# The head of a hybrid decoder layer: casts, reciprocal roots and norms reordered on three engines, weight pieces in other staging slots, q's first piece in halves

### What does this kernel compute?

```python
h = rms_norm(x, norm_pre)
z = h @ w_in                      # 1024 x 3584: seven blocks of 512 columns
su, sv, sg, rq, rk, rv, rg = split(z)      # su, sv = gelu(...)
a_out = silu(sg) * spatial_gating(su, sv, sgu_w, sgu_b, sgu_ln)  # layer_norm(v), masked 128x128 mix
q, k = rotary(rq, pos), rotary(rk, pos) * RET_DK ** -0.5
o, s_final = retention(q, k, rv, s0)       # chunks of 128, carried state, 4 heads
o = (o - mean(o)) * rsqrt(var(o) + LN_EPS) * ret_gn
b_out = silu(rg) * o
mix = concat([a_out, b_out]) @ w_out       # 1024 x 1024
x = x + rms_norm(mix, norm_post)
x = x + sigmoid(x @ w_ple_gate) * (p @ w_ple_proj)
```

### Which lines change?

The first piece of q is loaded as two DMAs of one k row block each, cast by two ScalarE instructions, and its matmuls run over the four tiles for k = 0 and then for k = 1. The output and gate pieces go to other staging slots; gate pieces 1 and 2 are cast by VectorE, and `gate_free`, which guards the memory of slots 8 and 9, names the other output piece accordingly. On VectorE `vx(4)` and `gn(4)` move behind later `x1` steps. On GpSimd `vh(2)` goes ahead of `grs(0)`, `rstd2(2)` ahead of the cast of gate piece 6, and the casts of gate pieces 0 and 2 leave the engine. On TensorE the second chunk of sg goes ahead of `o(3)`. No arithmetic is added or removed.

```diff
--- before.py
+++ after.py
@@ -51,9 +51,9 @@
         PIECES.append(("in_" + _b, _c, [0, 1, 2, 3, 4, 5, 6, 8, 9][len(PIECES) % 9] if (_b, _c) != ("sg", 3) else 3, IN_BY[_b][_c]))
 PIECES.append(("ws", 0, 5, "D"))
 for _k in range(8):
-    PIECES.append(("out", _k, [6, 8, 9, 3, 5, 6, 4, 8][_k], "AAADADAD"[_k]))
+    PIECES.append(("out", _k, [6, 9, 8, 4, 3, 5, 6, 9][_k], "AAADADAD"[_k]))
 for _k in range(8):
-    PIECES.append(("gate", _k, [3, 5, 6, 4, 7, 3, 6, 4][_k], "PA"[_k % 2]))
+    PIECES.append(("gate", _k, [3, 4, 5, 6, 7, 3, 6, 4][_k], "ADDAPAPA"[_k]))
 for _k in range(2):
     PIECES.append(("ple", _k, 7 - 4 * _k, "A"))
 
@@ -70,7 +70,7 @@
     _uses[_s] = _uses.get(_s, 0) + 1
     STG_USE.append(_uses[_s])
 
-SEMS = ("ident cf mask ropeC ropeM ropeT gbr gln gpost wsb pst0 pst1 xst vout spo sqA sqB "
+SEMS = ("stgq castQ ident cf mask ropeC ropeM ropeT gbr gln gpost wsb pst0 pst1 xst vout spo sqA sqB "
         "xt z_q z_k z_v z_sv z_su z_rg z_sg qk sc u o sgu mixtr out x1tr gate ple qp us "
         "sq tab vb qkTa sva sua rga sga sbf mixTa sq2 x1Ta x1D x1D0 x1D1 x1D2 x1D3 qkD qkD4 mixD mixDE2 mixDE3 mixE mixTd th castA castP "
         "identb xtD rab bns ln svn vx scd S gns gagg ot bias mixa bt xs x1 yg y castD qm vm usd "
@@ -324,7 +324,7 @@
         def gate_free(e, c):
 
             if c < 4:
-                n, k = CAST[PI["out", 7 if c < 2 else 2]]
+                n, k = CAST[PI["out", 2 if c < 2 else 7]]
                 e.wait_ge(sem[n], k)
             elif c < 6:
                 e.wait_ge(sem["mixb"], 4)
@@ -436,8 +436,10 @@
             e.dma_start(out=cf[:, 0:CF_ONE], in_=cf_d[:, 0:CF_ONE]).then_inc(sem["ident"], 16)
             for p in range(4):
                 load_x(p)
-            for c in range(2):
-                piece(PI["in_q", c])
+            for k in range(2):
+                e.dma_start(out=stg[0][:, k * 512:(k + 1) * 512], in_=w_in[k * 128:(k + 1) * 128, COL["q"] * 512:COL["q"] * 512 + 512]
+                            ).then_inc(d_stg[0] if k else sem["stgq"], 16)
+            piece(PI["in_q", 1])
             load_rope(0)
             for c in range(2, 4):
                 piece(PI["in_q", c])
@@ -446,26 +448,25 @@
                     piece(PI["in_" + b, c])
                 if b == "v":
                     e.dma_start(out=cf[:, CF_ONE:CF_LATE], in_=cf_d[:, CF_ONE:CF_LATE]).then_inc(sem["cf"], 16)
-            for s in (4, 1, 2, 0):
+            for s in (0, 1, 2, 4):
                 weights(IN_LAST[s])
-                if s == 1:
-                    load_xT(4)
+                if s == 0:
+                    load_x(4)
                 elif s == 2:
                     load_rope(4)
-                elif s == 0:
-                    load_x(4)
+                elif s == 4:
+                    load_xT(4)
             piece(PI["ws", 0])
             e.dma_start(out=cf[:, CF_LATE:CF_W], in_=cf_d[:, CF_LATE:CF_W]).then_inc(sem["mask"], 16)
-            for k in range(6):
+            for k in range(3):
                 piece(PI["out", k])
             e.wait_ge(sem["xTc"], 1)
-            for k in range(6, 8):
+            for k in range(3, 8):
                 piece(PI["out", k])
-            for k in range(3):
+            for k in range(4):
                 piece(PI["gate", k])
             qD(4)
             kD(4)
-            piece(PI["gate", 3])
             mixD(2)
             mixE(2)
             e.wait_ge(sem["mixa"], 4)
@@ -588,18 +589,25 @@
             def z_chunk(b, cc, tiles, banks):
 
                 nb = COL[b]
+                if b == "q" and cc == 0:
+                    e.wait_ge(sem["castQ"], 1)
+                    for p in tiles:
+                        if p == 0:
+                            e.wait_ge(sem["gpost"], 1)
+                        elif p == 2:
+                            e.wait_ge(sem["gln"], 1)
+                        elif p == 3:
+                            e.wait_ge(sem["ropeC"], 1)
+                        e.wait_ge(sem["xtD"], p + 1)
+                        e.matmul(out=banks[p], lhsT=T[p].A[:, 0, :], rhs=win[:, 0, nb * 512:(nb + 1) * 512], start=True, stop=False)
+                    weights(PI["in_q", 0])
+                    for p in tiles:
+                        e.matmul(out=banks[p], lhsT=T[p].A[:, 1, :], rhs=win[:, 1, nb * 512:(nb + 1) * 512], start=False, stop=False)
+                    return
                 weights(PI["in_" + b, cc])
                 for p in tiles:
                     if cc == 0:
-                        if b == "q":
-                            if p == 0:
-                                e.wait_ge(sem["gpost"], 1)
-                            elif p == 2:
-                                e.wait_ge(sem["gln"], 1)
-                            elif p == 3:
-                                e.wait_ge(sem["ropeC"], 1)
-                            e.wait_ge(sem["xtD"], p + 1)
-                        elif b == "k":
+                        if b == "k":
                             e.wait_ge(sem["xtD"], 4)
                         elif b == "sv":
                             e.wait_ge(sem["rab"], rot_n(p, "q") + 1)
@@ -853,9 +861,10 @@
             e.wait_ge(sem["S"], 3)
             state(3)
             z_chunk("sg", 0, all4, bank_a)
+            z_chunk("sg", 1, all4, bank_a)
             e.wait_ge(sem["ot"], 1)
             o(3, G[0])
-            for cc in range(1, 4):
+            for cc in range(2, 4):
                 z_chunk("sg", cc, all4, bank_a)
 
             weights(PI["ws", 0])
@@ -1193,7 +1202,10 @@
             sq(1)
             sq(2)
             sq(3)
-            cast("in_q", 0)
+            e.wait_ge(sem["stgq"], 16)
+            e.activation(out=win[:, 0, COL["q"] * 512:COL["q"] * 512 + 512], in_=stg[0][:, 0:512], func=AF.Copy).then_inc(sem["castQ"], 1)
+            e.wait_ge(d_stg[0], 16)
+            e.activation(out=win[:, 1, COL["q"] * 512:COL["q"] * 512 + 512], in_=stg[0][:, 512:1024], func=AF.Copy).then_inc(sem["castA"], 1)
             cast("in_q", 2)
             for c in range(4):
                 cast("in_k", c)
@@ -1219,39 +1231,39 @@
             vb(2, G[4])
             vb(3, TT[:])
             qkTa(3, PTB[3])
+            cast("in_rg", 3)
             sbf(0)
-            cast("in_rg", 3)
             table(AF.Silu, 1)
+            cast("in_sg", 2)
             sbf(1)
             rga(0, Z[0])
             rga(1, Z[1])
             rga(2, G[4])
             rga(3, TT[:])
             sbf(2)
-            cast("in_sg", 2)
+            cast("in_sg", 3)
             sq(4)
             sbf(3)
-            cast("in_sg", 3)
             cast("out", 0)
+            cast("out", 1)
             sga(0, Z[0])
             sga(1, Z[1])
             sga(2, G[4])
             sga(3, TT[:])
-            cast("out", 1)
             cast("out", 2)
+            cast("out", 4)
             mixTa(0)
-            cast("out", 4)
+            cast("out", 6)
             vb(4, zb(4, "v"))
             table(AF.Gelu_apprx_tanh, 2)
             sva(4, zb(4, "sv"))
             mixTa(1)
-            cast("out", 6)
             sua(4, zb(4, "su"))
             table(AF.Silu, 3)
-            cast("gate", 1)
+            cast("gate", 0)
+            cast("gate", 3)
             sq2(0, PAIR_A)
             rga(4, zb(4, "rg"))
-            cast("gate", 3)
             sq2(1, PAIR_B)
             cast("gate", 5)
             sq2(2, PAIR_A)
@@ -1506,7 +1518,7 @@
                 c = T[p]
                 if p == 0:
                     e.wait_ge(sem["gpost"], 1)
-                    n, k = CAST[PI["gate", 1]]
+                    n, k = CAST[PI["gate", 2]]
                     e.wait_ge(sem[n], k)
                 e.wait_ge(sem["rstd2"], p + 1)
                 e.scalar_tensor_tensor(out=BA[0][:], in0=pair, scalar=c.rstd2, in1=gpost[:], op0=ALU.mult,
@@ -1600,47 +1612,49 @@
             vx(2)
             vx(3)
             cast("in_v", 2)
+            cast("in_rg", 1)
             sc(0, G[0])
             sc(1, G[1])
             sc(2, G[2])
-            cast("in_rg", 1)
             S(0)
             gn(0, G[0])
+            cast("in_sg", 0)
+            S(1)
             sc(3, G[2])
-            S(1)
-            cast("in_sg", 0)
+            ot(0, G[0])
             S(2)
             gn(1, G[1])
-            ot(0, G[0])
             gn(2, G[2])
             S(3)
+            cast("ws", 0)
             ot(1, G[1])
             gn(3, G[0])
-            cast("ws", 0)
             ot(2, G[2])
             bias(0, G[1])
             ot(3, G[0])
             mixa(0, G[1])
             rab(4, "q", zb(4, "q"))
+            rab(4, "k", zb(4, "k"))
             cast("out", 3)
-            rab(4, "k", zb(4, "k"))
             bias(1, G[3])
             mixa(1, G[3])
             cast("out", 5)
             bias(2, G[2])
+            mixa(2, G[2])
             cast("out", 7)
-            mixa(2, G[2])
             bias(3, G[4])
             mixa(3, G[4])
+            cast("gate", 1)
             ln(4)
```

(29 more changed lines are left out.)

### What does the profiler show before the change?

The page is one execution under the profiler, slowest core; times in us unless marked ns, Lnnn a source line. Parts: engine busy times, 40 slices in busy tenths (PEclk is TensorE's granted clock), DMA queues, the critical chain, the costliest instruction groups (busy, mean ns, idle before and its releaser), DMA issues.

```text
span 401.2 us, 8090 instructions; the slowest of 8 cores (396.1 to 401.2 us)
## 1 busy us (share of the span) xinstructions
PE 382.2 (95%) x2227; PEld 184.5 (46%) x2227; DVE 299.2 (75%) x653; ACT 224.0 (56%) x377; POOL 220.9 (55%) x314
## 2 busy tenths in 40 slices
PE   5799998999899999999999999999998999999994
PEld 5344554444344444444544445444443444445541
DVE  3657758968887676878595969778785959778775
ACT  4366578685624846565564635745654655663542
POOL 1347857995675476675656272717355271818420
PEclk9699999999999999999999999999999999999999
DMA  7999978999969976468596479679887786730202
GB/s 215 310 333 296 319 244 246 262 292 286 269 137 230 258 155 156 111 157 154 154 155 145 105 196 212 196 195 204 192 204 143 178 185 116 176 88 20 78 2 105
DMA packets 72283, 75.01 MB, mean 187 GB/s; under 512 B 45360, under 2 KB 52272, under 8 KB 72240
## 3 DMA queue, kind: packets, MB, share of 16 engines
q1 hardware_dynamic: 69936, 72.41, 69.7%
q0 software_dynamic: 2304, 2.10, 4.4%
HBM read 52.60 MB, written 13.63 MB: 165 GB/s over the span
## 4 chain that ended last, share of the span: by engine, by line
PE 64%; DVE 13%; DMA 8%; issue 7%; POOL 4%; ACT 2%; SPq 1%; DVEq 0%; POOLq 0%; ACTq 0%
PE ps_z L645 23%; PE ps_g L791 11%; PE ps_g L764 9%; PE ps_g L615 5%; PE ps_z L615 3%; DMA s_xt<-s_qk 2%; DVE s_ba L1512 2%; DMA s_stage<-w_in 2%; DMA s_xt<-s_kr 2%; PE ps_g L807 2%; DVE s_x L1515 2%; PE ps_g L1015 2%; PE ps_t L615 2%; DVE s_stat L1471 1%; DVE s_tmp L1488 1%
## 5 line engine op out<-in xcount | busy, mean ns | idle before, releaser
L645 PE MATMUL ps_z<-s_win,s_xt 128*128 128x512 bf16 x672 | 153.1, 379 | 0.0
L645 PEld LDWEIGHTS ps_z<-s_win,s_xt 128*128 128x128 bf16 x672 | 64.0, 98 | 71.4
L791 PE MATMUL ps_g<-s_wgate,s_xt 128*128 128x512 bf16 x208 | 48.6, 379 | 2.9 <-DVE s_ba L1512 1.7
L1793 POOL TENSOR_TENSOR s_stat<-s_stat 128x4 f32<-128x4 f32 x17 | 4.6, 271 | 65.5 <-DVE s_stat L1475 65.5
L764 PE MATMUL ps_g<-s_wout,s_xt 128*128 128x512 bf16 x160 | 36.2, 379 | 1.3 <-DMA s_xt<-s_kr 1.3
L1185 ACT ACTIVATE s_ba<-ps_g 128x1024 f32<-128x1024 f32 x14 | 14.4, 1025 | 40.5 <-PE ps_g L791 40.5
L1163 ACT ACT_TABLE_LOAD x27 | 34.6, 1283 | 0.5
L791 PEld LDWEIGHTS ps_g<-s_wgate,s_xt 128*128 128x128 bf16 x208 | 19.4, 98 | 26.0 <-issue 5.1
L1522 DVE SCALAR_TENSOR_TENSOR s_ba<-s_ba,ps_g 128x1024 f32<-128x1024 f32 x15 | 18.3, 1220 | 16.2 <-ACT s_ba L1185 16.2
L1779 POOL TENSOR_TENSOR s_vh<-s_vb,s_cf 128x512 bf16<-128x512 bf16 x15 | 23.6, 1573 | 11.8 <-ACT s_vb L1119 11.8
L1770 POOL TENSOR_TENSOR s_qr<-s_tmp 128x512 bf16<-128x512 f32 x15 | 19.3, 1289 | 15.3 <-DVE s_tmp L1392 15.3
(11 more groups left out here) (264 smaller groups left out, 754.1 us busy)
## 6 DMA issues: line engine op xcount, KB each, us to landing
s_x<-x SPq DMA_DIRECT2D x16, 512.0 KB, 5.5
yp<-s_x SPq DMA_DIRECT2D x14, 512.0 KB, 4.0
s_stage<-w_in SPq DMA_DIRECT2D x13, 512.0 KB, 13.1
s_xst<-xT SPq DMA_DIRECT2D x13, 512.0 KB, 6.8
s_ba<-w_in SPq DMA_DIRECT2D x6, 512.0 KB, 13.8
s_wgate<-w_in SPq DMA_DIRECT2D x6, 512.0 KB, 13.9
s_stage<-st SPq DMA_DIRECT2D x10, 256.0 KB, 6.6
ss_out<-s_stage SPq DMA_DIRECT2D x10, 256.0 KB, 5.8
```

The source lines that it names most:

```text
L645: m = e.matmul(out=Z[n % 2], lhsT=T[p].A[:, k, :], rhs=win[:, k, nb * 512:(nb + 1) * 512], start=(k == 0), stop=(k == 7))
L791: m = e.matmul(out=bank, lhsT=c.A[:, k, :], rhs=wgate[:, k, n * 512:(n + 1) * 512], start=(k == 0), stop=(k == 7))
```

### What were the times without the change?

| | |
|---|---|
| time, median of 3 runs | 401.62 us |
| profiled execution, its own time | 402.77 us |
| its span on the slowest core (8 cores: 396.1 to 401.2) | 401.2 us |
| TensorE busy | 382.2 us, 95% |
| VectorE / ScalarE / GpSimd busy | 299.2 / 224.0 / 220.9 us |
| TensorE busy, 0 to 10 / 10 to 20 us | 5.93 / 7.30 us |
| granted TensorE clock, 10 to 20 us; mean of the span | 0.68; 0.989 |
| TensorE busy, 60 to 70 / 100 to 110 us | 8.96 / 8.13 us |
| DMA share, 20 to 110 us, in stretches of 10 us | 0.79 to 1.25 |

### What was expected?

TensorE was taken as the bound, busy 382.2 of 401.2 us; 1.3 + 0.7 + 0.4 + 1.2 = 3.6 us at most, 3.0 counted on, gave 398.6 us, 8 times in 10 between 396.3 and 401.2.

### What happened to the run time?

The edit cost 1.1% of the run time.

The changed kernel takes 407.02 us (median of 6 runs, 406.15 to 408.41), the kernel before 402.34 us in its 6 runs; the ratio is 1.0111 with a 95% interval of 1.0076 to 1.0145. It is slower by 1.1%, and 398.6 us was predicted. The profiled execution took 406.46 us by itself.

What follows compares the result with a forecast made beforehand.

Steps and rivals of the forecast that it cites:

- the start: First q matmul, waiting 2.14 us for its cast: loading and casting q's first piece in halves starts it 1.3 us earlier.
- the middle: Before the output projections: vh(2) ahead of grs(0) removes a 0.7 us wait, earlier sgu weight cast 0.4 us more.
- the end of the head: First gate matmul, waiting 1.73 us for x1(2): earlier root and later vx(4) and gn(4) take away 1.2 us.
- The forecast rival: VectorE stands in order for late gate pieces 1 and 2 by 2.5 us; about 402.6 us; slower given 0.10.
- The clock: Low clock between 10 and 20 us: a shorter gap before q could shorten it, 1 to 3 us more; smaller chance.

### Why was the prediction wrong?

**The outcome.** 398.6 us was predicted, 407.0 us measured, against 402.3 us for the kernel before. The main cause is the new order around x1 on VectorE and GpSimd, behind the first gate. (x1(p) is the VectorE step that adds tile p's normalized output projection to x and so frees the PSUM pair it read; the next gate projection writes there.) Put alone into the kernel before, this order raised the time from 401.92 to 405.41 us (a ratio of 1.0089, where the whole change has 1.0111). With the old order put back in the changed kernel the time fell from 407.02 to 404.82 us. So it explains 2.2 to 3.5 of some 5 us; the rest is told below as far as the runs show it.

**Where the forecast was lost.** By the first output projection, out(0), the forecast had the kernel 2.4 us ahead, and it was 0.4 us ahead; at the first gate it had 3.6 us at most, and it was 1.2; behind that it forecast no further shift, and at the gate of tile 2 the kernel was 3.0 us late (medians of the cores).

**What was right: the start.** The forecast was 1.3 us from q's first piece in halves. The wait for the first cast fell from 2.14 to 0.91 us, 1.2 us less, and q started 0.9 us earlier in the median of the cores. With this part alone the kernel took 401.28 us against 401.92: 0.6 us by the medians, and 0.2 to 2.2 us by the interval of the ratio (0.9945 to 0.9995), which holds the forecast 1.3.

**What led nowhere: the middle.** The prediction took 0.7 us for GpSimd's vh(2) and 0.4 us for the weights of the spatial gating (sgu) off the time. Both waits went, and TensorE was through with the head's sg some 3 us earlier. It then stood idle until the silu of tile 0's sg, 1.7 us in the mean of the cores and up to 2.4. ScalarE had two casts of output pieces ahead of it, of which one waited 2.23 us for its DMA and the other 1.08. With the second cast put back behind the silus, TensorE went on 1.6 us earlier and then waited 1.7 us for VectorE's mixa(0), the product that makes tile 0's mix; the time stayed at 406.66 us. So what TensorE gained here was given back while it waited for the other engines to deliver tile 0's mix, and out(0) moved by only 0.4 us (85.4 to 85.0).

**What failed: the end of the head.** The prediction said that 1.2 us of the 1.73 us wait of the first gate would go, because the reciprocal root of tile 2 moves ahead of a cast on GpSimd, and the layer norm vx(4) and the group-norm statistics gn(4) move behind x1(2) on VectorE. It did go: the first gate started 1.2 us earlier. The sum stopped there. It priced the two VectorE steps at their old place and not at their new one. In the trace of before, x1(3) started at 107.76 us and the gate of tile 1 at 109.30 us, and yg(0) (the product behind the gate of tile 0) at 112.37 us and the gate of tile 2 at 113.83 us. On all cores each of these two gates began 0.25 to 0.43 us after the instruction that frees its PSUM pair had ended. In the changed kernel, where TensorE does wait at these gates, 0.25 us pass as well, so the chain had at most 0.2 us to spare and any delay in it reaches TensorE. The change adds to it twice. GpSimd's root for the group norm, grs(4), had been done while the data of pT(0) (the cast of transposed p) was in flight; now it stands behind pT(0), waits for gn(4), and comes ahead of the root of tile 3, which ends 1.7 us later in the median of the cores. TensorE waits 2.3 us in the mean for x1(3). The two instructions of vx(4) stand between x1(3) and yg(0), and TensorE waits 1.3 us more at the gate of tile 2 on six of eight cores; on the other two the matmuls of gate 1 ran at 1.2 GHz and filled that time. From the first gate to the gate of tile 2 it was 8.8 us and is 13.0 us now. So the step that failed is the end of the sum, which took the moved steps as free at their new place.

**The forecast rival named the wrong engine.** It had VectorE standing in order for a late gate piece. VectorE waited for gate pieces 1 and 2 on one core of eight only, 0.6 us. ScalarE stood 1.7 to 3.5 us at gate piece 3 ahead of the square sum that releases x1(0), and GpSimd 1 to 3 us at gate piece 4 ahead of the root of tile 1. Out(2) waited 1.3 us for x1(0) in the mean of the cores, where it had been 0.3. With the x1 order and both casts put back, these waits were gone but for 0.2 us on one core, and the median core took 399.4 us instead of 402.8, of 398.1 before.

**The clock.** The forecast saw the clock as a chance on the good side. In the kernel before, five of the eight cores had a stretch at 1.2 GHz at the start of q, after 1.7 to 2.2 us of idle time; with the halves alone no core had one. The changed kernel moved the stretches to its new waits, on five cores. On its slowest core (columns: stretch, length, busy time of PE, PEld, DVE, ACT, POOL, granted clock, DMA share, GB/s):

```profile
70.00:80.00 10.00, 8.12 (x49) 4.05 (x51) 7.58 (x15) 7.20 (x9) 9.86 (x12) 0.83 0.89 295
...
110.00:120.00 10.00, 9.28 (x36) 4.00 (x38) 9.44 (x13) 1.02 (x1) 5.74 (x5) 0.83 0.53 119
```

```profile
71.82 2.54 PE L653 MATMUL ps_z<-s_win,s_stage 128*128 128x512 bf16 x8 [2.08 <-ACT s_wple L1148]
...
74.61 2.73 PE L653 MATMUL ps_z<-s_win,s_stage 128*128 128x512 bf16 x8
```

The same eight matmuls take 1.89 us at full clock in the kernel before (its timeline):

```profile
73.66 1.89 PE L645 MATMUL ps_z<-s_win,s_stage 128*128 128x512 bf16 x8
```

So these two groups alone cost 1.5 us behind a wait of 2.1. The Trainium skill, page "TensorE: Matmul & The Clock Gate", section "What's actually happening", says that the throttled state is the default and that activity releases it; by that rule a wait of TensorE can cost more than its own length, and the trace agrees.

**What stays open.** With the x1 order and the two gate casts put back, the median core is 1.3 us above the kernel before and the slowest 4.5 us (404.9 against 400.4). On the metric that kernel took 406.75 us, a ratio of 1.0095 (1.005 to 1.014) that does not differ from the changed kernel's, and no variant of the changed kernel came below 1.0072; the casts are a cause by the traces and the median core alone. In its profiled run the slowest core had a 2.0 us wait for a transposed k of tile 5, behind which the clock fell, and before it a 1.6 us wait behind a VectorE addition that took 4.82 us instead of 1.3. Why one core of eight meets such delays more often than in the kernel before was not isolated. The new slots and order of loads alone gave 403.10 us against 401.74, and the ratio's interval of 0.9973 to 1.0073 does not clear them. The other reorderings (the group norms and S on VectorE, norm, mixb and rot on GpSimd, sg ahead of o(3) on TensorE) were not tested alone.

### What carries over to other kernels?

Where each matmul group starts right behind the step that frees its accumulator, price a reordering at the place a step moves to, through the next two or three groups, and not only at the wait that it leaves. A cast of a weight that is still in flight stands in order ahead of everything behind it on its engine: put the small steps that TensorE waits for (roots, square sums, silus) ahead of it. Here that took 1.6 us off the median core (401.0 to 399.4) and nothing off the slowest, so it is an advice by the traces and not by the metric. The Trainium skill, page "Perfetto Trace Analysis", section "Optimization Strategy", advises to find the gaps on the engine that one optimizes for, and the instruction whose semaphore ends each; here the gap of 1.73 us led to the right instruction, but its removal had to be followed to the next two gates, where TensorE had not waited and now waited 2.7 and 1.3 us.

### What did the runs show of the hardware that was not expected?

A wait of TensorE of 2 us was at times followed by a stretch at 1.2 GHz and at times not: in the changed kernel the wait for tile 0's silu was 2.1 to 2.4 us on cores 1, 2, 4 and 6, and cores 1, 2 and 6 had the lower clock behind it while core 4 had none there. That can make the slowest of eight cores worse than the typical one. A kernel got shorter on the median core (401.0 to 399.9 us, when ScalarE's cast of gate piece 3 went behind the square sum) while the metric stayed (404.82 and 404.99 us).

VectorE's addition of two 128x1024 float32 tiles behind the gate of tile 0 took 1.27 to 1.28 us in 77 of the 80 traces of a core (ten kernels, eight cores) and 4.8 to 5.4 us in three. In all three it ended 1.09 us after the last of the four GpSimd instructions beside it (118.11 against 117.02 us in one). GpSimd's product of two 128x512 float32 tiles, one of these four, took 2.24 to 2.26 us wherever the addition was short, and 1.27 to 1.28 us in the three. This reads as one engine holding up the other, by turns; no run tested it.

The time less the span of its slowest core was 1.5 to 1.6 us for the kernel before and all kernels made from it, and 1.9 us for the changed kernel and all made from that. So some 0.4 us of the difference lie outside the recorded spans; the cause was not looked for.
